# Modulation chunks 8 to 11 of each layer loaded and summed at other points of the layer

## The edit

In every layer chunks 8 and 9 are summed before `shift(4)` and `shift(5)`, chunk 10 between `mod_out(5)` and `rope_q(0)`, and chunk 11 after `mod_out(7)`. The products and bias additions of chunks 10 and 11 also stand at earlier places, and the order of the loads follows: chunk 6 behind slot 3 of the input projection, chunk 10 and 11 both ahead of slot 6, and, in the first layer, chunks 5 and 6 behind the small weights, the router, `phi` and the gate bias.

```diff
@@ bank_plan
-          ("qk0", "a"), ("qk1", "a"), ("ck", "v"), ("cv", "v"), ("g1", "v"), ("ckT", "v"),
-          ("rv0", "a"), ("rv1", "a"), ("cs0", "v"), ("cs1", "v"), ("bo0", "v"), ("bo1", "v"), ("m0", "v"),
-          ("rowa0", "a"), ("rowa1", "a"), ("m1", "v"), ("mod10", "v"), ("mod11", "v"), ("rowb0", "a"), ("rowb1", "a"), ("rowk0", "a"), ("rowk1", "a")]
+          ("qk0", "a"), ("qk1", "a"), ("ck", "v"), ("cv", "v"), ("mod10", "v"), ("g1", "v"), ("ckT", "v"),
+          ("rv0", "a"), ("rv1", "a"), ("cs0", "v"), ("cs1", "v"), ("bo0", "v"), ("bo1", "v"), ("m0", "v"), ("mod11", "v"),
+          ("rowa0", "a"), ("rowa1", "a"), ("m1", "v"), ("rowb0", "a"), ("rowb1", "a"), ("rowk0", "a"), ("rowk1", "a")]
@@ SyncE, rest_of(l, ahead)
-                if l:
-                    load_mod(l, 5)
-                    load_mod(l, 6)
-                for j, slot, user in ((None, 3, "rf1"), (7, None, None), (8, 4, "rf3"), (9, 5, "rf5"), (10, 6, "cT"), (11, None, None)):
-                    if j:
-                        load_mod(l, j)
+                for j, slot, user in ((5, 3, "rf1"), (6, None, None), (7, None, None), (8, 4, "rf3"),
+                                      (9, 5, "rf5"), (10, None, None), (11, 6, "cT")):
+                    load_mod(l, j)
                     if slot:
                         filled(sp, l, user)
                         load_in(l, slot)
@@ SyncE, start of the first layer
             load_in(0, 2)
-            load_mod(0, 5)
-            load_small_weights(0)
-            load_mod(0, 6)
             sp.wait_ge(s_setup["gpsimd"], 3)
             sp.dma_start(wrt[:, :, 0:E], w_router.rearrange("(k p) e -> p k e", p=P)).then_inc(s_router, 16)
             sp.dma_start(rbias[:], router_bias.partition_broadcast(P)).then_inc(s_router, 16)
+            load_small_weights(0)
             load_phi(0)
             load_gate_bias(0)
@@ TensorE
                 done("cv", last)
+                mod(10)
                 tok("g1", 2, 0, 402, 1)
...
                 tok("m0", 0, 0, 512, 0)
+                mod(11)
                 pe.wait_ge(s_til, l * 4 + 4)
                 scaled_rows("a", 0)
                 tok("m1", 0, 0, 512, 1)
-                mod(10), mod(11)
                 scaled_rows("b", 4)
@@ VectorE
                 for j in range(6):
-                    if j < 4:
-                        mod_sum(d, l, FIRST + j)
-                    shift(j)
+                    mod_sum(d, l, FIRST + j), shift(j)
...
                 mod_out(4), mod_out(5)
+                mod_sum(d, l, 10)
                 rope_q(0)
-                mod_sum(d, l, 8)
                 rope_q(1)
                 mod_out(6), mod_out(7)
+                mod_sum(d, l, 11)
                 b = take("kn")
...
                 d(tt(K, K, spare, ALU.mult))
-                mod_sum(d, l, 9)
                 for part, (t0, t1) in ((0, (0, 2)), (1, (2, 3))):
...
                 ts(cg[:, 3], cg[:, 3], 0.5, None, ALU.mult).then_inc(s_cgr, 1)
-                mod_sum(d, l, 10)
                 free(rope("g0", 0, 2, [(0, 146, 4)], [(vwin[:, 0, :], 0, 128), (gsig[:, 0, :], 128, 18)]))
...
                 tt(kr[2][:, :, 32:64], kr[0][:, :, 32:64], kr[1][:, :, 0:32], ALU.add).then_inc(s_ckr, 1)
+                mod_out(10)
                 free(rope("g1", 1, 2, [(0, 146, 4)], [(vwin[:, 1, :], 0, 128), (gsig[:, 1, :], 128, 18)]))
...
                 ins.then_inc(s_cp, 1)
-                mod_sum(d, l, 11)
                 free(rope("m0", 0, 3, [(0, 0, 4)], [(vmob[:, 0, :], 256, 256)]))
+                mod_out(11)
                 free(rope("m1", 1, 3, [(0, 0, 4)], [(vmob[:, 1, :], 256, 256)]))
-                mod_out(10), mod_out(11)
```

## What the kernel has to compute

```python
c_act = jax.nn.silu(c)
for l in range(DEPTH):                                   # DEPTH = 2
    mod = (c_act @ w_mod[l] + b_mod[l])[:, None, :]      # 1024 x 6144 weights per layer
    sh1, sc1, g1, sh2, sc2, g2 = jnp.split(mod, 6, axis=-1)
    h = rms_norm(x, norm_mix[l]) * (1 + sc1) + sh1
    proj = h @ w_in[l]
    ...                                                  # NSA, MoBA and RWKV-7 heads
    x = x + g1 * (mix @ w_out[l])
    h2 = rms_norm(x, norm_ffn[l]) * (1 + sc2) + sh2
    x = x + g2 * moe_ffn(h2, w_router, router_bias, moe_w_gate[l], moe_w_up[l], moe_w_down[l])
return rms_norm(x, norm_final)
```

## The kernel as it stood

| | |
|---|---|
| time, median of 3 runs | 937.19 us (932.62 to 940.14) |
| profiled execution | 932.62 us, span 930.8 us |
| TensorE matmul busy | 821.7 us (88%) |
| VectorE busy | 650.5 us (70%) |
| ScalarE busy | 380.2 us (41%) |
| GpSimd busy | 57.4 us (6%) |
| DMA | 197.75 MB, mean 212 GB/s |
| `mod_sum` operations on 128x512 (L1688) | 112, and 16 more of L1690 |

### Profiler output for the unedited kernel

The page is one execution under the profiler, slowest core; times in us unless marked ns, Lnnn a source line. Parts: engine busy times, 40 slices in busy tenths (PEclk is TensorE's granted clock), DMA queues, the critical chain, the costliest instruction groups (busy, mean ns, idle before and its releaser), DMA issues.

```text
span 930.8 us, 15754 instructions
## 1 busy us (share of the span) xinstructions
PE 821.7 (88%) x5927; PEld 618.0 (66%) x5927; DVE 650.5 (70%) x1273; ACT 380.2 (41%) x666; POOL 57.4 (6%) x70
## 2 busy tenths in 40 slices
PE   3899799989888789999958999989979679999993
PEld 0687565679853668777747876568864367787872
DVE  2354877455465789999856768755547579899974
ACT  2101201255233576777621011124522348778751
POOL 0000220230000000000000022032000000000000
PEclk9899599999799799999997999999989779999998
DMA  8999765920024269999786976720000509999951
GB/s 322 377 305 309 285 204 185 355 95 4 2 92 166 105 223 357 357 359 361 248 287 184 329 262 204 271 92 4 2 3 0 181 1 309 362 338 353 366 197 45
DMA packets 135144, 197.75 MB, mean 212 GB/s; under 512 B 14240, under 2 KB 87698, under 8 KB 135058
## 3 DMA queue, kind: packets, MB, share of 16 engines
q1 hardware_dynamic: 133906, 195.50, 60.9%
q10 hardware_dynamic: 1152, 1.05, 0.5%
HBM read 194.44 MB, written 1.05 MB: 210 GB/s over the span
## 4 chain that ended last, share of the span: by engine, by line
PE 26%; issue 21%; DVE 2%; DMA 1%; POOL 1%; ACT 0%; ACTq 0%; DVEq 0%; POOLq 0%
PE bank L801 5%; PE bank L820 4%; PE bank L1119 3%; PE bank L969 3%; PE bank L703 2%; DMA rwkv_rows<-attention_room 1%; PE bank L1169 1%; PE bank L1170 1%; PE bank L1171 1%; PE bank L979 1%; PE bank L1280 1%; PE bank L869 1%; PE bank L836 1%; PE bank L998 0%; POOL rwkv_rows L1591 0%
## 5 line engine op out<-in xcount | busy, mean ns | idle before, releaser
L2093 DVE TENSOR_TENSOR gate_up_low<-weight_ring,gate_up_high 128x1024 fp32r<-128x1024 f32 x128 | 150.2, 1218 | 11.4 <-ACT gate_up_high L1468 11.3
L1468 ACT ACTIVATE gate_up_high<-weight_ring 128x1024 fp32r<-128x1024 f32 x128 | 131.2, 1055 | 53.8 <-DMA weight_ring<-in_moe_w_up_dram 40.4
L1169 PE MATMUL bank<-gate_up_high,slot_T_high 128*128 128x512 f32 x256 | 103.8, 406 | 1.9 <-ACT permutation_T L1499 1.5
L801 PE MATMUL bank<-activations_T,weight_ring 128*128 128x256 f32 x416 | 98.3, 401 | 3.3 <-ACT activations_T L1352 2.1
L1170 PE MATMUL bank<-gate_up_low,slot_T_high 128*128 128x512 f32 x256 | 101.0, 395 | 0.0
L1171 PE MATMUL bank<-gate_up_high,slot_T_low 128*128 128x512 f32 x256 | 100.9, 394 | 0.0
L801 PEld LDWEIGHTS bank<-activations_T,weight_ring 128*128 128x128 f32 x416 | 84.1, 203 | 16.4 <-issue 3.7
L820 PE MATMUL bank<-weight_ring,activations_T 128*128 128x384 f32 (+2 forms) x256 | 94.2, 523 | 0.2 <-DMA weight_ring<-in_w_in_dram 0.2
L2093 DVE TENSOR_TENSOR down_low<-weight_ring,down_high 128x1024 fp32r<-128x1024 f32 x64 | 75.6, 1222 | 0.3 <-ACT down_high L1474 0.3
L820 PEld LDWEIGHTS bank<-weight_ring,activations_T 128*128 128x128 f32 x256 | 48.2, 192 | 39.7 <-issue 15.6
L1474 ACT ACTIVATE down_high<-weight_ring 128x1024 fp32r<-128x1024 f32 x64 | 67.7, 1058 | 16.1 <-DMA weight_ring<-in_moe_w_down_dram 16.1
(11 more groups left out here) (324 smaller groups left out, 1328.5 us busy)
## 6 DMA issues: line engine op xcount, KB each, us to landing
modulation_ring<-in_w_mod_dram SPq DMA_DIRECT2D x44, 1024.0 KB, 5.5
weight_ring<-in_moe_w_gate_dram SPq DMA_DIRECT2D x64, 512.0 KB, 4.8
weight_ring<-in_moe_w_up_dram SPq DMA_DIRECT2D x64, 512.0 KB, 6.0
weight_ring<-in_moe_w_down_dram SPq DMA_DIRECT2D x32, 1024.0 KB, 6.1
weight_ring<-in_w_in_dram SPq DMA_DIRECT2D x9, 2048.0 KB, 11.1
weight_ring<-in_w_out_dram SPq DMA_DIRECT2D x4, 2048.0 KB, 10.1
weight_ring<-in_w_mod_dram SPq DMA_DIRECT2D x4, 1024.0 KB, 11.6
weight_ring<-in_w_in_dram SPq DMA_DIRECT2D x2, 1608.0 KB, 9.5
```

The source lines that it names most:

```text
L801: last = mm(b[:, at:at + SEQ], ring[:, r, k, c0:c0 + P], actT[:, k, :], start=k == 0, stop=k == KD - 1)
L1169: mm(out_, a_hi, b_hi, start=start, stop=False)
L1468: A(parts(gu_hi[j], 4 * c)[part], parts(ring[:, j], 4 * c)[part], ACT.Copy).then_inc(s_guhi[c], 1)
L2093: tt(lo, w, hi.bitcast(F32), ALU.subtract).then_inc(lo_sem, 1)
```

## Timing with the edit

The kernel now needs 4.0% more time.

| | before | after |
|---|---|---|
| median time | 935.85 us (4 runs, 932.62 to 940.14) | 973.22 us (4 runs, 969.89 to 978.91) |
| ratio to before | | 1.0403, 95% interval 1.0335 to 1.0471 |
| span of the profiled execution | 930.8 us | 970.8 us |
| TensorE matmul busy | 821.7 us | 833.2 us |
| mean granted TensorE clock, profiled execution | 0.940 | 0.911 |

The change costs 37 us by the medians. The work is the same to within 0.7 us of VectorE and to the byte. The profiled execution is 40 us longer: TensorE stands 28.5 us more (the span less its busy time is 109.1 us before and 137.6 us after), and its own products, the same in number, take 11.5 us more at a lower granted clock (the share of full speed that the chip allowed it). One figure given ahead of the prediction has to be mended: a half of a modulation chunk (512 rows of 512 floats) is 1,024 KB, not 512 KB, so a chunk is 2 MB.

A forecast was written before the change was run, and what follows sets the result against it. The prediction took TensorE to bound this stage, with the moved sums delaying the last shift and so its in-order list. It summed 937 + 5 (second layer) + 12 (first layer) - 2 (coming back) = 952 us, range 938 to 967 us.

The forecast's parts named there:

- The second layer's term: Second layer: last shift at least 3 us later by VectorE's work, 4 more by 2 MB slots, 2 hidden: +5 us.
- TensorE's in-order list is delayed from the LoRA products on: Both layers: whatever delays the last shift delays the first LoRA product (L836), and from there TensorE's whole in-order list.
- A step of sum and shift is 7.6 us against 6.7 us of TensorE: Feature products: sum 6 us plus shift 1.6 us exceeds TensorE's 6.7 us, so six steps end behind the features.
- Behind the last shift, as before, one sum ahead of the drain of q1; now the drain of q0 waits for it too: After the last shift: mod_out and one sum precede the drain of q1, now also that of q0; no separate size given.
- First layer +12 us: First layer: two more sums of 6 us before the last shift and no slack, VectorE already standing 11.5 us: +12 us.
- Chunk 5 now queues behind the small weights: First layer: chunk 5's load goes behind the small weights, a reason within the +12 us, without its own size.
- -1 us a layer comes back, as VectorE is lighter: After the LoRA products: VectorE is 12 us lighter in each layer, but TensorE hardly waits for it there: -1 us each.

## Review

### Why the time rose by 37 us, and what the prediction missed

The prediction was 952 us with a range of 938 to 967 us; measured were 973.22 us, against 935.85 before (ratio 1.0403, interval 1.0335 to 1.0471). The side was right, the size was not. In the profile, which is 40 us longer where the prediction had 15, the first layer was 12.3 us late at its block products (predicted 12 less 1) and the second added 17.5 us (predicted 5 less 1). The second layer's term is the one that failed. The other 10 us arise outside, 4.0 us between the block products of the first layer and the second layer, and 6.8 us between the block products and the output projection of the second. In both TensorE's granted clock was lower (0.93 against 0.95 in the greater part of the former, 0.86 against 0.94 in the latter, which is untouched code); the prediction had no term for it.

**The main cause.** The change costs time because it puts two more modulation sums, chunks 8 and 9, ahead of the last token shift on VectorE, and with them their 4 MB of loads. The LoRA products need the last shift, and TensorE's list is in order. The last shift ended 17.3 us later in the first layer and, counted from the layer's first product, 21.2 us later in the second. With this part of the change alone the kernel took 958.6 us beside 936.9 us before (ratio 1.0248, interval 1.0202 to 1.0293). What the change does with chunks 10 and 11 adds the rest that is clear of the noise: the change without its later loads of chunks 5 and 6 took 969.0 us, 10 us above that. Part of it is seen: the sum of chunk 10 stands ahead of the drains of q0 and q1, for whose banks the last LoRA products wait.

**"TensorE's in-order list is delayed from the LoRA products on": right.** TensorE stood 24.4 us at them in the first layer, 6.0 us before, and 14.0 us in the second, nothing before.

**"A step of sum and shift is 7.6 us against 6.7 us of TensorE", and from it +5 us for the second layer: this step failed.** It took the pace from VectorE's operations and put 4 us on top for two slots. In the second layer the loads set it. A chunk is 2 MB, and there is one buffer for each half, so a half goes out only when the last one was summed. In the second layer of the changed kernel chunks 6, 7 and 8 began 8.2 and 7.9 us apart, and chunk 9 began 12.7 us behind chunk 8, because its load went out behind 2 MB of the input projection and took 9.85 us instead of 5.00. For chunk 6, behind another 2 MB, VectorE stood 7.5 us. In the last 15 us before the LoRA products the queue moved 384 to 390 GB/s: this is the changed kernel, first layer 96 to 112 us, second layer 559 to 574.3 us (length, then busy time and instructions of TensorE, its weight loads, VectorE, ScalarE and GpSimd; the last three columns are granted TensorE clock, busy share of the DMA engines as the profile counts it, and GB/s).

```profile
96.00:112.00 16.00, 0.00 (x0) 0.00 (x0) 11.34 (x17) 0.00 (x0) 0.00 (x0) 0.50 1.05 390
559.00:574.30 15.30, 6.12 (x30) 4.22 (x28) 11.27 (x19) 0.47 (x2) 0.00 (x0) 0.75 1.05 384
```

Two runs took one cost away each from the kernel that has only the early sums of chunks 8 and 9 (1.0248 of before). With the loads of these two chunks left out and all sums kept it came down to 1.0112 (interval 1.0073 to 1.0150); with these sums cut from eight operations to two and all loads kept it stayed at 1.0201 (1.0164 to 1.0238). Taking out the 9 us of work in a layer mostly turned work into waiting for the same loads. So the loads come to about half of what the early sums cost in time, or more, and to most of it in the second layer: without them the block products came 2.7 us later there than before, counted from the layer's first product, with them 10.1 us. In the first layer the sums' own work is more: the last shift still came 12.4 us late without the loads, 15.9 us with them, and the block products 4.7 us and 7.6 us.

The prediction's sum for the second layer was 3 us by VectorE's work and 4 us by the slots, less 2 us hidden: +5 us. Both terms were wrong, in ways that partly cancel: the last shift came 21.2 us later, not 7, and q0 and q1 hid 11.8 us of it, not 2, since before it had ended 12.3 us ahead of the first LoRA product. That left 9.4 us at the first LoRA product, and 16.9 us at the last.

**"Behind the last shift, as before, one sum ahead of the drain of q1; now the drain of q0 waits for it too": seen, but put at nothing in the second layer's sum.** Before, that sum ran from 543.0 to 549.6 us while TensorE made q1 and the first LoRA products, and cost nothing. After the later shift nothing covered it: the 18 LoRA products took 12.3 us from first to last start, 4.8 us before, with a second stand of 4.79 us between them. The rest, 2.7 us, is the clock. Having stood, TensorE did these products at a median of 631 ns (480 ns before in that layer), with a granted clock of 0.54 on average from 574.3 to 588.2 us, so mostly at 1.2 GHz, the lower of its two levels, against 0.72 in the same stretch before (548.6 to 554.8 us). The Trainium skill, "TensorE: Matmul & The Clock Gate", section "What's actually happening", says of this clock that "the default state is throttled, and activity releases the throttle"; the 16 us without a product in the first layer, at 0.50, agree.

**"First layer +12 us": near, in part by luck.** The reason given, two sums of 6 us and no slack, agrees with the 12.4 us that the early sums cost the last shift without their loads. But with the loads the first LoRA product came 17.3 us later; at the block products 12.3 us were left because 5.0 us came back by TensorE's clock, as told below.

**"Chunk 5 now queues behind the small weights": no cost.** With only the loads of chunks 5 and 6 moved the kernel took 936.99 us against 936.86. Chunk 5 was 10.6 us late, chunk 7 0.8 us, since before VectorE had stood 11.5 us for chunk 7, whose load then went out behind `phi`, the gate bias and slot 3 of the input projection. On top of the early sums the later loads may cost some 4 to 6 us, of which the run gives no certain size.

**"-1 us a layer comes back, as VectorE is lighter": not seen.** In the first layer 5.0 us came back between the LoRA products and the block products, but by TensorE's clock. This is that stretch before and after, in the same columns:

```profile
108.10:178.10 70.00, 67.82 (x361) 43.69 (x359) 46.47 (x107) 10.35 (x22) 12.14 (x18) 0.92 0.71 244
125.70:190.40 64.70, 62.24 (x364) 39.83 (x362) 33.86 (x90) 10.43 (x23) 11.25 (x17) 1.00 0.48 161
```

VectorE has 12.6 us less to do in it, yet that gave nothing back: TensorE stands 2.2 us in it before and 2.5 us after, and its own busy time fell by 5.6 us at a clock of 1.00 against 0.92. In the second layer, where the clock was 1.00 in both, nothing came back (16.9 us late at the last LoRA product, 17.5 us at the block products).

Left open: how the 10 us of chunks 10 and 11 divide. The sum of chunk 10 is seen in both layers (12.2 to 12.3 us of LoRA products against 7.4 us without), but at the block products only 4.5 us of it were left in the first layer and 2.8 us in the second. The sum of chunk 11 ahead of the key norms, the earlier products of both chunks with their banks, and the order of their loads were not tried alone. Open too is how much of the lower mean clock (0.907 to 0.920 in every execution of the changed kernel, 0.923 to 0.942 before) follows from TensorE's standing.

### What to carry to other kernels

Moving a sum over streamed weights moves its bytes too: besides the engine's own operations, count the turn of the single buffer (here 5.0 us of load behind 2.9 us of use) and every MB that queues ahead of the load, at what the queue delivers (here some 390 GB/s), and take the larger; 2 MB of another load made the step 12.7 us. A wait on a load early in a stretch is free if a later one waited for the same bytes; the one to watch is the last wait in front of the in-order engine. Test "work or load" by taking out each in turn: with one gone the other may fill the gap, as the short sums did here.

### What the runs showed of the hardware that was not expected

A 1,024 KB half load on an otherwise free queue took 5.00 to 5.30 us from issue to landing, and 9.85 to 10.09 us right behind a 2 MB transfer. The same untouched stretch of the second layer took 87.2 to 94.5 us over the eight profiled executions, at a granted clock of 0.94 in the kernel before (87.7 us) and 0.86 in the changed one (94.5 us), so a difference of 7 us between two profiles need not come from the code that differs. Moving work on VectorE changed what TensorE's own products took: 833.2 us busy against 821.7 for the same 5,927 products.
